# A value projection's 64-token tile turned round (its weight columns stationary), and the forget gate on 32-column groups

## What was changed

In the third token tile the operands change places: 128 of the slab's columns at a time are stationary and the 64 tokens move, so each step has six matmuls where it had three. The result comes out with columns on partitions; ScalarE copies it out of its bank, TensorE turns it back by two transposes at the ninth step of the slab after (after the last slab, at the phase's end), and ScalarE copies it out again. The forget logits are no longer made at each step: eight matmuls with 16 columns of weights (padded to 32) stationary and all 320 tokens moving run on four groups of 32 columns of the array, four of them at step 1 and four at step 3 of slab 0; ScalarE keeps the four partial sums, and three matmuls against a matrix of ones and zeros add them and turn them to token rows at step 14. The memset of the unused half of the third tile's last columns comes again on GpSimd, since that space is borrowed.

```diff
-        self.wlf = sb("wlf", [P, KT, FH])
+        self.wlf_pad = sb("wlf", [P, KT + 1, FH])
+        self.wlf = self.wlf_pad[:, 0:KT, :]
...
-        self.ada_sum = self.x_flat[:, KT * T + T + 120:KT * T + T + 128]
+        self.row_sum = self.x_flat[:, KT * T + T + 120:KT * T + T + 136]
+        self.ada_sum = self.row_sum[:, 0:8]
...
+            dve.memset(k.wlf_pad[:, KT, :], 0.0)
...
-            dve.tensor_reduce(k.ada_sum[:], k.ident[:].rearrange("p (j c) -> p c j", c=32)[:, 0:8, :], AX.X, ALU.add)
+            dve.tensor_reduce(k.row_sum[:], k.ident[:].rearrange("p (j c) -> p c j", c=32)[:, 0:FH, :], AX.X, ALU.add)
...
@@ -2135,8 +2138,18 @@
             nc.Block() as block:
         turned, turned0 = k.sig["turned"].sem, k.sig["turned"].take(8)
         copied, copied0 = k.sig["copied"].sem, k.sig["copied"].take(8)
+        rows_done, rows_done0, rows_kept, rows_kept0 = k.sig["grown"].sem, k.sig["grown"].take(1), k.sig["old"].sem, k.sig["old"].take(1)
+        taken, taken0 = k.sig["squared"].sem, k.sig["squared"].take(n_slabs)
+        sample_turned, sample_turned0 = k.sig["summed"].sem, k.sig["summed"].take(n_slabs)
+        spare = k.squares[:].rearrange("p a n -> p (a n)")[:, 0:P]
+        by_column = [v_new[:, 2, 3 * 256 + P * (s % 2):3 * 256 + P * (s % 2) + P] if s < 3 else spare for s in range(n_slabs)]
+
+        def sample_bank(s):
+            return k.ps[3 * (s % 2) + 2]
         wide = k.squares[:].rearrange("p a n -> p (a n)")[:, 0:7 * P].rearrange("p (t n) -> p t n", n=P)
         logits = k.ps[6][:, 0:3 * FH].rearrange("p (t h) -> p t h", h=FH)
+        lf_rows, forget = k.ps[7][:, 0:T], k.wlf_pad[:].rearrange("p k h -> p (k h)")
+        lf_kept = neg_rows[:, 0:T]
         own_sums, past_sums = k.ps[6][:, 0:T], k.ps[7]
         prompt_wide = [(wide[:, 4, :], P), (wide[:, 5, :], P)]
         sample_wide = [(wide[:, t, :], P) for t in range(PAST // P)] + [(wide[0:TS, 6, :], TS)]
@@ -2173,6 +2186,33 @@
                     rows(past_sums[:, (n - 2) * P:(n - 1) * P], sample_wide, n - 2)
                 elif n == 6:
                     rows(own_sums[:, TP:T], sample_wide, 4).then_inc(sums_done, 1)
+
+            def sample(bank, x_hi, x_lo, w_hi, w_lo, kt):
+                for half in range(2):
+                    c = slice(P * half, P * half + P)
+                    last = k.three(pe, bank[:, TS * half:TS * half + TS], w_hi[:, c], w_lo[:, c], x_hi, x_lo,
+                                   start=(kt == 0 and half == 0), stop=(kt == KT - 1 and half == 1))
+                return last
+
+            def sample_turn(s):
+                pe.wait_ge(taken, taken0 + s + 1)
+                for half in range(2):
+                    last = pe.transpose(sample_bank(s)[0:TS, P * (half + 1):P * (half + 2)], by_column[s][:, TS * half:TS * half + TS], k.ident[:])
+                last.then_inc(sample_turned, 1)
+
+            def forget_rows(part):
+                for q in range(4):
+                    kt = 4 * part + q
+                    last = pe.matmul(lf_rows[32 * q:32 * q + 32, :], forget[:, FH * kt:FH * kt + 32], h32[:, kt, :], start=(part == 0),
+                                     stop=(part == 1))
+                if part:
+                    last.then_inc(rows_done, 1)
+
+            def forget_logits():
+                pe.wait_ge(rows_kept, rows_kept0 + 1)
+                for t, (t0, nt) in enumerate(TOKEN_TILES):
+                    last = pe.matmul(logits[0:nt, t, :], lf_kept[:, t0:t0 + nt], k.row_sum, start=True, stop=True)
+                last.then_inc(lf_done, 1)
 
             def turn(n):
                 if n == 0:
@@ -2199,44 +2239,67 @@
                 for t, (t0, nt) in enumerate(TOKEN_TILES):
                     for kt in range(KT):
                         x_hi, x_lo = h_hi[:, kt, t0:t0 + nt], h_lo[:, kt, t0:t0 + nt]
-                        last = k.three(pe, k.ps[3 * (s % 2) + t][0:nt, 0:256], x_hi, x_lo, w_hi[:, kt, :], w_lo[:, kt, :],
-                                       start=(kt == 0), stop=(kt == KT - 1))
+                        if t < 2:
+                            last = k.three(pe, k.ps[3 * (s % 2) + t][:, 0:256], x_hi, x_lo, w_hi[:, kt, :], w_lo[:, kt, :],
+                                           start=(kt == 0), stop=(kt == KT - 1))
+                        else:
+                            last = sample(k.ps[3 * (s % 2) + t], x_hi, x_lo, w_hi[:, kt, :], w_lo[:, kt, :], kt)
                         if t == 2 and kt == KT - 1:
                             last.then_inc(k.split_read, 1)
                         step = t * KT + kt
-                        if s == 0:
-                            last = pe.matmul(logits[0:nt, t, :], h32[:, kt, t0:t0 + nt], k.wlf[:, kt, :], start=(kt == 0),
-                                             stop=(kt == KT - 1))
-                            if t == 2 and kt == KT - 1:
-                                last.then_inc(lf_done, 1)
+                        if s >= 1 and step == 8:
+                            sample_turn(s - 1)
+                        if s == 0 and step in (1, 3):
+                            forget_rows(step // 2)
+                        elif s == 0 and step == KT + 6:
+                            forget_logits()
                         elif s == 2 and step % 3 == 2:
                             sums(step // 3)
                         elif s % 2 and step % 6 == 5:
                             turn(4 * (s // 2) + step // 6)
 
+            sample_turn(n_slabs - 1)
+
         @block.scalar
         def _(act):
             run = k.act_chain.on(act)
 
+            def sample_rows(s):
+                act.wait_ge(sample_turned, sample_turned0 + s + 1)
+                act.activation(v_new[0:TS, 2, s * 256:(s + 1) * 256], sample_bank(s)[0:TS, P:3 * P], ACT.Copy).then_inc(emptied, 1)
+
             def finish(s):
                 act.wait_ge(k.split_read, n0 + s + 1)
-                for t, (t0, nt) in enumerate(TOKEN_TILES):
-                    last = act.activation(v_new[0:nt, t, s * 256:(s + 1) * 256], k.ps[3 * (s % 2) + t][0:nt, 0:256], ACT.Copy)
-                last.then_inc(emptied, 1)
+                if s == n_slabs - 1:
+                    act.wait_ge(sums_done, 1)
+                act.activation(by_column[s], sample_bank(s)[:, 0:P], ACT.Copy).then_inc(taken, 1)
+                for t in range(2):
+                    act.activation(v_new[:, t, s * 256:(s + 1) * 256], k.ps[3 * (s % 2) + t][:, 0:256], ACT.Copy)
 
             k.ahead_hi(act, n0 + AHEAD - 1)
             for s in range(n_slabs):
                 if s >= 1:
                     finish(s - 1)
                 k.ahead_hi(act, n0 + s + AHEAD)
+                if s == 0:
+                    act.wait_ge(rows_done, rows_done0 + 1)
+                    act.activation(lf_kept, lf_rows, ACT.Copy).then_inc(rows_kept, 1)
                 if s == 1:
                     act.wait_ge(pre, 1)
                     run(act.activation(lt[:], logf[:], ACT.Abs))
                     run(act.activation(lt[:], lt[:], ACT.Exp, scale=-1.0))
                     act.activation(lt[:], lt[:], ACT.Ln, bias=1.0).then_inc(ln_ready, 1)
+                if s >= 1:
+                    sample_rows(s - 1)
                 if s == 2:
                     query.early_act(act)
             finish(n_slabs - 1)
+            sample_rows(n_slabs - 1)
+
+        @block.gpsimd
+        def _(pool):
+            pool.wait_ge(sample_turned, sample_turned0 + 3)
+            pool.memset(v_new[TS:P, 2, 3 * 256:D], 0.0)
 
         @block.vector
         def _(dve):
```

More of the change, by code:

```diff
@@ L539, in setup_phase @@
         other(k.wba[:], i["gdn_w_in"][0].rearrange("(k p) n -> p k n", p=P)[:, :, 4 * D:GDN_IN])
-        other(k.wlf[:], i["kv_w"].rearrange("(k p) n -> p k n", p=P)[:, :, 2 * D:2 * D + FH])
+        other(k.wlf, i["kv_w"].rearrange("(k p) n -> p k n", p=P)[:, :, 2 * D:2 * D + FH])
         other(k.w_router[:], i["moe_router_w"][0].rearrange("(k p) n -> p k n", p=P))
```

## What the kernel has to compute

```python
hk = _rmsnorm(x, p['kv_norm_g']) * (1 + sc_kv) + sh_kv
kvp = hk @ p['kv_w']                     # D_MODEL = 1024 -> 2 * 1024 + 16
k_new = kvp[..., :FOX_W].reshape(B, T, FOX_HEADS, FOX_HEAD_DIM)
v_new = kvp[..., FOX_W:2 * FOX_W].reshape(B, T, FOX_HEADS, FOX_HEAD_DIM)
logf_new = jax.nn.log_sigmoid(kvp[..., 2 * FOX_W:].astype(jnp.float32) + p['kv_b_f'].astype(jnp.float32))
...
f_k = jnp.cumsum(logf_all, axis=1)
```

## The kernel as it stood

| what | value |
|---|---|
| time, median of 3 runs | 1648.2 us (1645.4 to 1649.45) |
| profiled execution, its span | 1646.8 us |
| TensorE matmul busy | 1573.3 us (96%) |
| TensorE weight load busy | 1328.3 us (81%) |
| VectorE busy | 1146.8 us (70%) |
| ScalarE busy | 960.1 us (58%) |
| value phase, first matmul of slab 0 to last of slab 3 | 661.3 us to about 709.6 us of the span |

### Its profile

One profiled execution on the slowest core, in us unless ns is written; L12 is line 12 of the kernel. 1 busy time (PEld: TensorE's weight loads), 2 busy tenths in 40 slices (PEclk: granted clock), 3 DMA queues, 4 the chain that ended last, 5 costly groups with the idle time before them and its releaser, 6 DMA issues. The chain is left out here.

```text
span 1646.8 us, 25652 instructions
## 1 busy us (share of the span) xinstructions
PE 1573.3 (96%) x10477; PEld 1328.3 (81%) x10477; DVE 1146.8 (70%) x1263; ACT 960.1 (58%) x1175; POOL 106.0 (6%) x193
## 2 busy tenths in 40 slices
PE   6999889989999998999889999999999999999997
PEld 4999567769999997996867888888888888888885
DVE  4775641585444456346678888888888888888887
ACT  3553423655333445326757777777777777777775
POOL 2210100000000000000011010100101010000021
PEclk9999899999999999999999999999999999999999
DMA  9720986479552558369339999999999999999995
GB/s 344 234 78 1 351 286 218 150 238 241 147 152 93 178 183 289 103 205 371 104 103 364 364 370 383 357 387 359 379 369 371 383 356 386 362 372 362 371 379 189
DMA packets 268971, 450.05 MB, mean 273 GB/s; under 512 B 12793, under 2 KB 125818, under 8 KB 268846
## 3 DMA queue, kind: packets, MB, share of 16 engines
q1 hardware_dynamic: 264312, 433.72, 76.0%
q0 software_dynamic: 3632, 13.11, 2.0%
q10 hardware_dynamic: 902, 1.50, 0.3%
HBM read 423.78 MB, written 24.51 MB: 272 GB/s over the span
## 5 line engine op out<-in xcount | busy, mean ns | idle before, releaser
L3114 DVE TENSOR_TENSOR w_lo_late<-raw,w_hi_late 128x2048 fp32r<-128x2048 f32 x262 | 598.4, 2290 | 102.2 <-ACT w_hi_late L2962 100.8
L2962 ACT ACTIVATE w_hi_late<-raw 128x2048 fp32r<-128x2048 f32 x262 | 502.6, 1918 | 156.7 <-PE bank L470 156.7
L468 PE MATMUL bank<-w_hi_late,hg_hi 128*128 128x512 f32 (+1 forms) x768 | 292.5, 381 | 1.7 <-ACT hg_hi L2979 0.9
L469 PE MATMUL bank<-w_lo_late,hg_hi 128*128 128x512 f32 (+1 forms) x768 | 289.4, 377 | 0.0
L470 PE MATMUL bank<-w_hi_late,hg_lo 128*128 128x512 f32 (+1 forms) x768 | 289.4, 377 | 0.0
L339 DVE TENSOR_TENSOR w_lo_main<-raw,w_hi_main 128x2048 fp32r<-128x2048 f32 (+1 forms) x50 | 112.4, 2248 | 89.1 <-ACT w_hi_main L331 89.1
L468 PEld LDWEIGHTS bank<-w_hi_late,hg_hi 128*128 128x128 f32 x768 | 144.6, 188 | 30.8 <-DVE w_lo_late L3114 1.2
L470 PEld LDWEIGHTS bank<-w_hi_late,hg_lo 128*128 128x128 f32 x768 | 144.6, 188 | 29.3
L469 PEld LDWEIGHTS bank<-w_lo_late,hg_hi 128*128 128x128 f32 x768 | 144.7, 188 | 28.0
L468 PE MATMUL bank<-w_hi_late,act_hi 128*128 128x512 f32 x352 | 142.1, 404 | 0.5 <-DVE w_lo_late L3114 0.3
L470 PE MATMUL bank<-w_hi_late,act_lo 128*128 128x512 f32 x352 | 139.6, 397 | 0.0
(11 more groups left out here) (559 smaller groups left out, 2792.2 us busy)
## 6 DMA issues: line engine op xcount, KB each, us to landing
raw<-in_moe_w_gate SPq DMA_DIRECT2D x88, 1024.0 KB, 7.3
raw<-in_moe_w_up SPq DMA_DIRECT2D x88, 1024.0 KB, 7.3
raw<-in_moe_w_down SPq DMA_DIRECT2D x88, 1024.0 KB, 6.4
ada_delta<-in_ada_w SPq DMA_DIRECT2D x32, 1024.0 KB, 7.7
raw<-in_gdn_w_in SPq DMA_DIRECT2D x16, 1024.0 KB, 11.4
raw<-in_ada_w SPq DMA_DIRECT2D x12, 1024.0 KB, 7.1
slot_rows_far<-zero_row SPq DMA_DIRECT2D x1, 12288.0 KB, 38.7
raw<-in_ffn_w_gate SPq DMA_DIRECT2D x22, 512.0 KB, 4.5
```

What stands on the lines that cost most here:

```text
L468: pe.matmul(out, w_hi, x_hi, start=start, stop=False)
L469: pe.matmul(out, w_hi, x_lo, start=False, stop=False)
L2962: act.activation(k.w_hi[:, m % SPL, :], k.raw[:, k.slot(m), :], ACT.Copy).then_inc(k.hi_ready, 1)
L3114: dve.tensor_tensor(k.w_lo[:, m % SPL, :], k.raw[:, k.slot(m), :], k.w_hi[:, m % SPL, :], ALU.subtract).then_inc(k.raw_split, 1)
```

## Forecast, written ahead of the run

TensorE was taken to bound the value phase, so all terms add on its path: 9 + 1 + 0.4 - 4.2, about 6 us slower. The forecast was 1654 us, between 1644 and 1659.

## Measured

Change in run time: +0.94%.

The changed kernel takes 1661.38 us (median, 1660.28 to 1665.94) against 1646.8 us for the kernel before on the same chip: ratio 1.0094, interval 1.0081 to 1.0108, 14.6 us slower. The profiled execution has a span of 1658.9 us.

The account below looks back on a forecast made before the run.

Parts of the forecast that it names:

- sign: Whole kernel: slower, about 6 us; chances 0.49 slower by over 0.3%, 0.36 within 0.3%, 0.15 faster by over 0.3%.
- 9 + 1 + 0.4 - 4.2 = about 6 us slower: Value phase on TensorE: third tile 9 us, transposes back 1, longer tail 0.4, less 4.2 saved on forget logits.
- The third tile's pace: Value phase, third tile: 192 matmuls at 0.105 us, 20.2 us, replace 96 at 0.117 us, 11.2 us: 9 us more.
- The forget gate's saving: Slab 0: forget logits cost about 6.4 us; 16 records take 1.2 us, turning and switches about 1: saves about 4.2 us.
- Transposes back and the longer tail: Value phase: eight transposes with their switches add about 1 us; copy, transpose, copy at the end about 0.4 us.
- The strongest way to the other side: Third tile: short split-half loads let 64-column matmuls follow at 0.06 us, no extra tile cost, about 1645 us; no separate chance.

## Looking back

### Why the prediction was wrong: right in sign and in its terms at full clock, blind to the clock

**The outcome and its main cause.** The change makes the kernel 14.6 us slower (1661.38 against 1646.8 us), where 1654 us, 6 us above the 1648.2 us then known for the kernel before, was forecast and 1659 us was the upper bound. The value phase grew by 14.27 us, from 50.02 to 64.29 us, from two causes, both in the third token tile turned round. First, 192 matmuls with 128 stationary and 64 moving columns replace 96 with 64 stationary and 256 moving ones, and cost nearly as much each (0.111 and 0.117 us at full clock). Second, in each slab the run of these matmuls made the granted clock of TensorE fall from 1.00 to 0.50, with the engine busy all the time. With the third tile's moving side widened from 64 to 128 tokens, at the same pace, number and order, the clock stayed at 1.00 and the phase took 57.11 us: 7.2 us of the phase go with the clock, and 7.1 us with the work at full clock, in which the forget gate's gain is already taken off. Spreading the same 64-column matmuls among 256-column ones over the slab kept the clock at 1.00 as well (56.77 us). The changed kernel's own rows agree: some 16 us of its phase ran at 0.50 with TensorE busy, at 0.21 us a matmul instead of 0.11 to 0.12, which by an estimate from these numbers is 7 to 8 us lost.

**The step that failed** is the one that put every term on TensorE's path at rates read where the engine ran at full clock and added them: "9 + 1 + 0.4 - 4.2 = about 6 us slower". It took for granted that the clock stays at 1.00, which was so in this phase before. At full clock the phase grew by 7.1 us, near those 6; what the sum lacks is the 7.2 us of the clock. The rows of the changed kernel show 1.00 until 669 us, 0.68 in the next microsecond and 0.50 from 670 us, while 64-column matmuls had been running since 665 us; the 256-column matmuls of the next slab then ran at half rate too, until about 676 us. So the fall costs not only the tile that brings it on but also the start of the slab behind it. The Trainium skill, "TensorE: Matmul & The Clock Gate", section "What's actually happening", says that the clock is throttled by default and that the engine's activity releases it. These rows show throttling of an engine that was busy 1.00 of each microsecond, so a busy row is no assurance of the clock.

**The third tile's pace was read rightly.** The nearest row, plain float32 matmuls of the same shape, gave 0.105 us each; at full clock 0.111 us was measured, 192 x 0.111 - 96 x 0.117 = 10.1 us more instead of 9. That the stationary side's load sets the pace was a guess there; two kernels show it for 64 and 128 columns. With 128 instead of 64 moving tokens the pace stayed at 0.11 us, and with 64 instead of 128 stationary columns it fell to 0.058 us. The Trainium skill, "TensorE: Matmul & The Clock Gate", section "LDWEIGHTS (loading the stationary operand)", gives a load as the number of stationary columns divided by 1.2, in ns; by that, an estimate is 107 ns for 128 columns and 53 ns for 64. The trace agrees within a tenth at full clock, 111 and 58 ns; at the clock of 0.50 the matmuls with 128 stationary columns came at 0.21 us.

**The forget gate's saving was read rightly.** 4.2 us was forecast from a 32-column form elsewhere in the kernel; with the forget gate alone changed the kernel took 1641.65 against 1645.92 us, 4.3 us less, and the phase was 3.83 us shorter. This half of the change is worth keeping by itself.

**Transposes back and the longer tail** were put at 1.4 us. At full clock the phase grew by 7.1 us, and 10.1 us for the tile less 3.8 us for the forget gate leave 0.8 us for them, by difference.

**The strongest way to the other side**, loads so short that matmuls follow at 0.06 us, did not come: the pace was 0.111 us. It is what 64 stationary columns do (0.058 us), with which, half the tile's values left out, the kernel took 1645.22 us.

**What stays open.** In the kernels with the turned tile, the part of the kernel behind the value phase took 936.8 to 938.6 us, against 935.5 us before and 934.2 us with the forget gate alone. In the changed kernel the clock was still 0.50 when the next phase began, until 723.5 us. With the third tile alone changed, with its matmuls spread and with 64 columns stationary it was at 0.50 there as well, or fell there; in these four profiles the first 33 us of that phase took 1.6 to 1.9 us more than before. With 128 tokens moving the clock was 1.00 there and these 33 us took 0.3 us more, yet the whole part was 938.1 us. What makes the clock fall as that phase begins, when it had stayed at 1.00 until then, and the rest of these 1 to 3 us were not settled. Nor do these runs show whether other shapes than 128 stationary and 64 moving columns make the clock fall.

### What to carry to other kernels

Before turning a matmul round, compare the load of the stationary columns with the moving columns: with 128 stationary columns, 64 and 128 moving ones both cost 0.111 us here, nearly what 256 moving ones cost, so halving the moved columns twice while doubling the matmuls nearly doubled the tile's time at full clock. Check the granted clock of a stretch, not only the busy time: here a run of matmuls with 128 stationary and only 64 moving columns halved it with no idle gap and slowed the matmuls that followed, and spreading them among long ones, or even moving more columns for nothing, made the kernel 4 to 6 us faster. Measure the halves of a two-part change by themselves: here one by itself gained 4.3 us and the other by itself cost 23.6 us.

### What was not expected of the hardware

- The granted clock of TensorE fell from 1.00 to 0.50 with the engine busy 1.00 of each microsecond; before the fall it ran matmuls of 128 stationary and 64 moving columns for 4.3 us in slab 0, and for 5 to 6 us, other short matmuls among them, in the others. With 128 moving columns at the same 0.11 us, and with the 64-column matmuls spread among 256-column ones, it stayed at 1.00 in the phase.
- Doubling the moved columns made the kernel 6.2 us faster (1655.22 against 1661.38 us); it was still 9.3 us slower than the kernel before.
